# Transposing the retention results by DMA instead of on TensorE in a hybrid decoder block

### What is the reference?

```python
    def step(state, qkv):
        qc, kc, vc = qkv                                                   # (B,H,C,d)
        scores = jnp.einsum('bhid,bhjd->bhij', qc, kc) * intra_decay
        out = (jnp.einsum('bhij,bhje->bhie', scores, vc)
               + jnp.einsum('bhid,bhde->bhie', qc * q_decay, state))
        state = chunk_decay * state + jnp.einsum('bhjd,bhje->bhde', kc * k_decay, vc)
        return state, out
...
        ret = retention(q, k, v, positions)
        ret = rms_norm(ret) * jax.nn.silu(rg.reshape(B, S, RET_HEADS, RET_DV).astype(jnp.float32))
...
        y = (gt[:, :, 0] * (ret @ w_br_ret[l])
             + gt[:, :, 1] * (dif @ w_br_diff[l])
             + gt[:, :, 2] * (mo @ w_br_mem[l]))
```

### Which lines change?

`r_tail` no longer transposes on TensorE. It issues one DMA with `transpose=True` from SP's queue for each chunk (128 x 512 bf16, 128 KB), from `rets` straight into the strided place in `RT`. The four TensorE transposes and the VectorE copy are gone, and `r_tail` no longer takes bank 7, which `r_kt` and the scores still use. A `rets` buffer can be written again when the DMA that read it has landed. The cost model takes 0.35 us of the queue and bytes/200e3 us for the transfer, plus the model's fixed 2.5 us.

```diff
+        def flip(out, in_, reads, writes, nbytes):
+
+            return Op("sp", lambda e: e.dma_start(out=out, in_=in_, transpose=True), reads, writes, 0.35,
+                      dma=nbytes / 200e3)
+
...
             yield stt(rets[i][:, :], bk(o), s1, sgR[pp][:, c * TT:(c + 1) * TT], ALU.mult, ALU.mult,
                       [bkb[o], ssqb[col], sgRb[pp][c]], [retsb[i]], TT)
             r_out.put(o)
-            yield r_tp.free
-            b = r_tp.get()
-            pb = bk(b).bitcast(BF16)
-            for e in range(4):
-                yield tp(pb[:, e * 128:(e + 1) * 128], rets[i][:, e * 128:(e + 1) * 128], [retsb[i]], [bkb[b]], e == 3)
+            o3 = RT[:, (t * 16 + h * 4) * TT:(t * 16 + h * 4 + 4) * TT].rearrange("p (a b) -> p a b", a=4)
+            yield flip(o3[:, :, c * 128:(c + 1) * 128], rets[i][:, :], [retsb[i]], [RTb[t * 4 + h]], 131072)
             rets_s.put(i)
-            o3 = RT[:, (t * 16 + h * 4) * TT:(t * 16 + h * 4 + 4) * TT].rearrange("p (a b) -> p a b", a=4)
-            yield cp(o3[:, :, c * 128:(c + 1) * 128], pb[:, 0:512].rearrange("p (a b) -> p a b", a=4), [bkb[b]],
-                     [RTb[t * 4 + h]], TT)
-            r_tp.put(b)
             flags.add(("rt", u, c))
```

### What does the profiler show before the change?

The page is one execution under the profiler, slowest core; times in us unless marked ns, Lnnn a source line. Parts: engine busy times, 40 slices in busy tenths (PEclk is TensorE's granted clock), DMA queues, the critical chain, the costliest instruction groups (busy, mean ns, idle before and its releaser), DMA issues.

```text
span 2430.6 us, 34958 instructions; the slowest of 8 cores (2426.6 to 2430.6 us)
## 1 busy us (share of the span) xinstructions
PE 2362.1 (97%) x13824; PEld 1145.7 (47%) x13824; DVE 1271.2 (52%) x2475; ACT 960.7 (40%) x1647; POOL 141.1 (6%) x173
## 2 busy tenths in 40 slices
PE   6999999999999999999999999999999999999998
PEld 2444444444444444454444465565554444444443
DVE  5577334486566554112443576677664555343334
ACT  3111110246666665134731387788861121101110
POOL 1000000110000000000000111112100110000000
PEclk9999999999999999999999999999999999999999
DMA  8221221340120203143011200110205321210203
GB/s 232 40 57 24 50 46 30 99 104 18 35 36 18 53 1 70 26 80 68 16 20 36 53 2 1 36 19 2 36 2 139 70 44 35 53 35 18 53 18 139
DMA packets 17294, 116.19 MB, mean 48 GB/s; under 512 B 2160, under 2 KB 2416, under 8 KB 5872
## 3 DMA queue, kind: packets, MB, share of 16 engines
q0 software_dynamic: 10512, 75.50, 17.3%
q1 hardware_dynamic: 6624, 38.44, 4.7%
HBM read 172.66 MB, written 16.78 MB: 78 GB/s over the span
## 4 chain that ended last, share of the span: by engine, by line
PE 92%; ACT 4%; DVE 3%; issue 1%; DMA 0%; SPq 0%; DVEq 0%; ACTq 0%
PE pw L597 91%; ACT ET L608 2%; PE pw L601 1%; ACT nrs L608 1%; DMA xT<-x 0%; DVE dU L612 0%; DVE qraw L631 0%; ACT sgt L608 0%; ACT L608 0%; ACT stbf L608 0%; DVE hT L612 0%; DVE dU L631 0%; DVE dn L612 0%; DVE mqn L612 0%; DVE drc L612 0%
## 5 line engine op out<-in xcount | busy, mean ns | idle before, releaser
L597 PE MATMUL pw<-hT,wbuf 128*128 128x512 bf16 x4864 | 1171.7, 381 | 12.1 <-DVE hT L612 4.4
L597 PEld LDWEIGHTS pw<-hT,wbuf 128*128 128x128 bf16 x4864 | 470.8, 98 | 546.5 <-issue 30.2
L608 ACT ACTIVATE sgf<-pw 128x512 f32<-128x512 f32 x176 | 104.2, 596 | 705.3 <-PE pw L597 705.3
L597 PE MATMUL pw<-uu,wbuf 128*128 128x512 bf16 x1408 | 334.4, 379 | 0.0
L597 PE MATMUL pw<-wbuf,hT 128*128 128x512 bf16 x1280 | 313.9, 379 | 0.0
L608 ACT ACTIVATE ET<-pw 128x1024 bf16<-128x1024 f32 (+1 forms) x288 | 265.8, 973 | 64.2 <-PE pw L597 62.6
L620 DVE TENSOR_TENSOR uu<-pw,sgf 128x512 bf16<-128x512 f32 x176 | 120.9, 690 | 279.1 <-PE pw L597 278.8
L597 PEld LDWEIGHTS pw<-uu,wbuf 128*128 128x128 bf16 x1408 | 137.8, 98 | 165.9
L597 PE MATMUL pw<-Vd,ET 128*128 128x129 bf16 x2176 | 174.3, 220 | 7.2 <-ACT ET L608 4.2
L597 PEld LDWEIGHTS pw<-wbuf,hT 128*128 128x128 bf16 x1280 | 121.4, 98 | 126.5 <-issue 0.8
L612 DVE SCALAR_TENSOR_TENSOR xT<-pw,xT 128x512 f32<-128x512 f32 x192 | 130.7, 689 | 75.7 <-PE pw L597 71.9
(11 more groups left out here) (128 smaller groups left out, 2246.7 us busy)
## 6 DMA issues: line engine op xcount, KB each, us to landing
wbuf<-w_in POOLq DMA_DIRECT2D x26, 1024.0 KB, 10.2
wbuf<-w_ffn_in POOLq DMA_DIRECT2D x21, 1024.0 KB, 9.0
wbuf<-w_ffn_out POOLq DMA_DIRECT2D x10, 1024.0 KB, 8.6
xs<-xT SPq DMA_DIRECT2D x4, 2048.0 KB, 14.1
xT<-x SPq DMA_DIRECT2D x6, 1024.0 KB, 24.3
wbuf<-w_br_ret POOLq DMA_DIRECT2D x4, 1024.0 KB, 9.4
wbuf<-w_mem_kv POOLq DMA_DIRECT2D x4, 1024.0 KB, 11.6
x2l<-xs SPq DMA_DIRECT2D x2, 2048.0 KB, 15.0
```

What stands on the lines that cost most here:

```text
L597: return Op("pe", lambda e: e.matmul(out, lhsT=lhsT, rhs=rhs, start=start, stop=stop, **kw), reads, writes, n / 2400.0 + 0.003, 0.17, sign ...
L608: return Op("act", lambda e: e.activation(out=out, in_=in_, func=func, **kw), reads, writes, c, 0.08, fuse=("accum_out" not in kw), tab=TA ...
```

### How long did it take before?

| what | value |
|---|---|
| time, median of 3 runs | 2433.17 us (lowest 2432.62) |
| profiled execution | 2431.69 us; span of its slowest core 2430.6 us |
| PE / DVE / ACT / POOL busy, share of the span | 97% / 52% / 40% / 6% |
| chain that ended last: PE | 92% of the span |
| retention: first and last start of a write to `rets` | 551.2 and 941.7 us, 64 writes |
| 660 to 760 us, inside retention: PE / DVE / ACT busy | 99.70 / 58.93 / 65.27 us of 100 |
| the same stretch: DMA share, granted TensorE clock | 0.18, 1.00 |

### Faster or slower?

Change in run time: -0.69%.

The changed kernel takes 0.9931 of the time before (95% interval 0.9915 to 0.9947): 2416 us where the kernel before takes 2433, a gain of 16.8 us (12.9 to 20.7). The prediction was 2422 us.

What follows compares the result with a forecast made beforehand. TensorE was taken to bound the kernel where the change acts. 2433 us less 14 for transposes and 3 for their waits, plus 6 for late landings, gave 2422 us, range 2414 to 2500.

Steps and rivals of the forecast that it cites:

- The path: Where the change acts, TensorE bounds the kernel, busy 99.7 of 100 us from 660 to 760 us; VectorE and ScalarE follow.
- TensorE's time for the transposes: 256 transposes leave TensorE in r_tail; four hold it 0.22 us, so 64 chunks give back 14 us.
- The copies: 27.0 us of copies into RT leave VectorE, which is off the path: worth nothing directly.
- The DMA's duration: Each of 64 transposing DMAs of 128 KB lands in 3 to 6 us, on average hidden: one chunk every 6.2 us.
- The 3 us for TensorE's waits: The 2.8 us in which TensorE's transposes waited for rets go too, counted as 3 us gained.
- 6 us for late landings: Late DMA landings make VectorE stand before rets, rotations are late and projection banks stay full: 6 us lost.
- The strongest way to the other side: DMAs run serially, needing over 6.2 us per chunk, and pace retention; at 8 us: 115 us cost, about 2530 us.

### Why was the prediction right?

The prediction said 2422 us, a gain of 11; measured were 2416 us, a gain of 16.8, only 2 us above the lower end of the range (2414 to 2500). The path and the main term were right; an allowance of 6 us on the other side was not, and without it the forecast would have been closer.

- **The main cause: TensorE's time for the transposes.** It was read as 0.22 us for four, 64 times, 14 us, in a stretch where TensorE was busy 99.7 of 100 us. Putting the 256 transposes back into the changed kernel, with the copies still gone and the order of everything else unchanged, took it from 2416 to 2430 us: by the ratios, 14.8 of the 16.8 us gained, with TensorE busy 15.7 us longer (2360.8 against 2345.1). The mean duration of one in the trace, 223 ns, would have given 256 x 0.223 = 57 us; only the distance between starts (0.22 us for all four) is what a short matmul costs a full TensorE.

- **The copies: said to be worth nothing, and not contradicted.** All that is left of the gain beside the transposes is 2 us, less than the measurements are uncertain by. These 2 us are the net of the copies gone, of the scheduler's new order and of everything else, and no run parts them, so a gain and a loss that cancel aren't excluded. Copies aren't free in every order: put back beside the transposes, close behind the gating, they took the kernel 10 us further than the transposes alone; VectorE then stood 57.7 us for TensorE, where it stood 30.7 in the kernel before. Whether the copies cost a little where the kernel before had them wasn't settled: the run made for it (the kernel before, with DMAs in place of the copies and the transposes kept) took 2478.5 us, because it brought in 44.7 us of waits for the DMAs.

- **The DMA's duration: right side, not tight.** The estimate was 3 to 6 us for 128 KB; measured were 2.4 us in the median and 16.6 us at worst. Only landings beside weight loads are long: in the four stretches between them (551 to 595, 640 to 698, 740 to 802 and 845 to 905 us) none took over 4.2 us.

- **The 3 us for TensorE's waits: not shown.** The prediction let the 2.8 us go in which the transposes waited for rets. In the changed kernel TensorE still waits 2.2 us for rets, in two other matmuls. That 14 + 3 us come to what was measured is within the uncertainty, and in part luck.

- **The failed step: 6 us for late landings.** The mechanism was named correctly: a late landing makes VectorE stand before rets, the rotations behind it are late, and projections stop. In the changed kernel it costs nothing: not one write of rets waited for a DMA, and with the DMAs left out altogether the kernel took the same time (2416 us). What was missed is that the program's order isn't given. A scheduler makes it from a cost model, and the change gave that model a DMA to reckon with. With the same instructions in the old order the kernel took 2462 us, 30 us slower than before the change: six writes of rets waited 44.4 us in all for landings, and against the changed kernel TensorE was idle 33.1 us longer and, at a lower clock (0.987 in the mean against 0.995), busy 11.5 us longer. Where that was looked at, the old order had VectorE write the last chunk of a head soon after the third, while the DMA that held its buffer took 11.3 us beside two weight loads, and VectorE stood 10.0 us; in the new order it was written 16.3 us after the third, and a DMA of 16.6 us cost nothing. So the term was about 0 in one order and about 45 us in the other, and 6 us was right for neither. Without it the sum was 2433 - 14 - 3 = 2416 us. How the model comes to the better place can be read in the code, and was not tried apart: it keeps one clock for all DMAs, the weight loads among them (1 MB / 105e3 bytes per us = 10 us each), so behind two loads it expects a transposing DMA late, counts its rets buffer as taken, and finds VectorE other work first.

- **The strongest way to the other side was real, at about three times the load.** It said that retention takes the pace of the DMAs once they need more than the 6.2 us between chunks. With each DMA issued three times, a chunk took 9.1 us and the kernel 201 us more than with one. The changed kernel needs 2.4 us of its 6.3 in the median.

The Trainium skill's page "VectorE: DVE Perf Modes", section "The three transpose paths", gives 390 ns for a 128x128 transpose on TensorE and 1309 ns by DMA, and its section "Rules for kernel authors" advises TensorE wherever the result may go to PSUM. Here the measurement decides otherwise: TensorE's transposes took 223 ns each in the trace and cost it 0.055 us each (0.22 us for four), but it was the engine that set the time, and four blocks by one DMA landed in 2.4 us beside it at no cost that was measured. By the page "DMA: Bandwidth & Descriptors" of the Trainium skill, section "Issuing engines are not separate DMA queues", DMAs started by SP and by GpSimd run on the same 16 engines and interleave; the landings that grow from 2.4 to 16.6 us beside GpSimd's weight loads agree.

### What carries over to other kernels?

Work that is cheap on the engine which sets the time is worth moving to one that is slow but idle, as long as each piece lands before its buffer is needed again. Judge that by the longest landing, beside the big loads, and not by the median: two buffers and a median of 2.4 us were not enough in one order of the instructions and free in another. Where a cost model orders the program, a change of its inputs is a change of its own: keep the old order in one experiment and the new order in another before you put the time down to the operation.

### What did the runs show of the hardware that was not expected?

- A transposing DMA of 128 x 512 bf16 from SBUF to SBUF landed in 2.4 us, faster than the 3 to 6 us estimated from the landings of 1 MB loads. On the queues' lines it made 34,816 small packets (hardware_dynamic from 6624 to 41440, 544 for each), and it took the queue 1.2 us.
- Beside two 1 MB loads the landing took up to 16.6 us, and up to 19.1 us in the old order (no run took the loads away): seven to eight times the median, although the DMA engines were busy only 30% of the time from 660 to 760 us. From 740 to 745 us in the old order, inside such a landing, the share was 0.93 (below). A mean hides where the DMA engines are full.
- Waits cost clock as well. In the old order with DMAs TensorE's granted clock was 0.93 from 660 to 760 us and 0.95 from 860 to 960, where TensorE was busy 89.26 and 94.03 of 100 us; in the changed kernel, busy 99.52 of 100, it was 1.00 from 660 to 760. Around the wait shown above, TensorE did nothing from 738.7 to 749.3 us; the clock stood at 0.50, its lower level of 1.2 GHz, from 745 to 755 us, and from 750 to 755 us TensorE, busy throughout, ran 13 matmuls where it ran 28 in the next 5 us at 0.99. The windows of the old order (length, then PE busy and the other engines, clock, DMA share, GB/s):

```profile
660.00:760.00 100.00, 89.26 (x437) 40.70 (x436) 50.69 (x88) 56.37 (x128) 1.59 (x3) 0.93 0.28 50
860.00:960.00 100.00, 94.03 (x469) 43.48 (x470) 54.45 (x94) 58.92 (x130) 0.53 (x1) 0.95 0.20 36
...
735.00:740.00 5.00, 3.72 (x17) 1.39 (x15) 1.95 (x3) 3.05 (x10) 0.00 (x0) 1.00 1.09 156
740.00:745.00 5.00, 0.00 (x0) 0.00 (x0) 0.00 (x0) 0.00 (x0) 0.00 (x0) 0.65 0.93 183
745.00:750.00 5.00, 0.66 (x2) 0.28 (x3) 2.15 (x4) 0.00 (x0) 0.00 (x0) 0.50 0.41 83
750.00:755.00 5.00, 5.00 (x13) 1.76 (x12) 2.97 (x5) 0.00 (x0) 0.00 (x0) 0.50 0.14 26
755.00:760.00 5.00, 5.00 (x28) 2.32 (x26) 2.91 (x6) 2.15 (x4) 0.00 (x0) 0.99 0.00 0
```
